# Output projection spread over all buffers and banks and begun beside the last heads, in a two-layer hybrid decoder step on eight cores

## The edit

- **Start.** ScalarE does a one-column copy before the first weight split, right after the vectors have landed, so that its table is loaded then. GpSimd's four DMAs of constants wait for the first low half of the normed x (`n_lo` 1).
- **Gate banks.** Tiles 8 and 9 swap banks and waits: 8 takes banks 6, 7 and waits for the gates, 9 takes banks 4, 5 and waits for the turned new keys.
- **Attention's beginning.** Decode's exponent on ScalarE moves from between two V tiles to behind the last one. The split of unit 1 leaves the last V tile, that of unit 2 leaves the place ahead of v = 0; they move into v = 2 and v = 4. VectorE's decode inverse and diagonal move behind the two biases of v = 0.
- **Output projection.** From unit 3 on the weights use all 6 raw and 7 split slots; each m has a bank of its own (`O1_BANK`); the feeds of units 3 to 6 are ahead of the projection (in v = 2 to 17 and at the head of s7). PE begins it at v = 16 between the value products (`out1_part`), each step waiting for the low half of the head pair that it reads. SyncE loads units 5 and 6 once decode's values are used.
- **Norm rows and FFN.** ScalarE's feeds in s7 stand behind the round's square, VectorE's behind its norm add; unit 5 of the FFN is split ahead of the norm's mean. Four of the eight normed rows are made at step i = 0, four at i = 1.

```diff
-    RS_ = [slot(i, 2, 4, 6) for i in range(N_UNITS)]
-    WS_ = [slot(i, 3, 5, 7) for i in range(N_UNITS)]
+    U_MORE = U_OUT1 + 3
+    RS_ = [slot(i, 2, 4) if i < U_MORE else (1, 0, 2, 3, 4, 5)[(i - U_MORE) % 6] for i in range(N_UNITS)]
+    WS_ = [slot(i, 3, 5) if i < U_MORE else (3, 4, 5, 6, 2, 0, 1)[(i - U_MORE) % 7] for i in range(N_UNITS)]
...
-    OUT_AHEAD = (2, 3, 4, 5, 6, 7, 10, 11)
+    OUT_AHEAD = (7, 8, 9, 10, 11, 11, 11, 11)
...
             if n == 8:
+                pe.wait_ge(g_out, 24)
+            if n == 9:
                 pe.wait_ge(r_kt, KT // 2 + 1)
-            if n == 9:
-                pe.wait_ge(g_out, 24)
...
-        return (4, 6)[n - 8] if n >= 8 else 2 * (n % 2)
+        return (6, 4)[n - 8] if n >= 8 else 2 * (n % 2)
...
         act.wait_ge(v_in, 16)
+        act.activation(SC[:, 0, 0:1], vec[:, V_LAM:V_LAM + 1], ACT.Copy)
         feed_hi(act, 0)
...
-                if i == 0:
-                    for k in range(KT):
+                if i < 2:
+                    for k in range(4 * i, 4 * i + 4):
                         normed(dve, k)
...
-            if t == NT5 - 1:
+            if t == NT5 - 1 and g < 3:
                 feed_hi(act, U_V1 + 2 * g + 3)
...
-            if n == DECODE_AT[-1] + 1:
-                act.wait_ge(b_mn, 1)
-                act.activation(SS[:, :], SS[:, :], ACT.Exp, bias=NMN[:, 0:1], scale=-1.0,
-                               accum_out=DNS[:, 0:1]).then_inc(b_p, 1)
+        act.wait_ge(b_mn, 1)
+        act.activation(SS[:, :], SS[:, :], ACT.Exp, bias=NMN[:, 0:1], scale=-1.0,
+                       accum_out=DNS[:, 0:1]).then_inc(b_p, 1)
...
+    O1_BANK = (7, 0, 1, 2, 3, 4, 5, 6)
+
+    def out1_part(pe, m, ks):
+
+        i, bank = U_OUT1 + m, O1_BANK[m]
+        if ks[0] == 0:
+            pe.wait_ge(w_lo, i + 1)
+            if m == 0:
+                pe.wait_ge(b_lo, 1)
+            elif m < 5:
+                pe.wait_ge(a_red, NU_)
+            elif m < 7:
+                pe.wait_ge(a_pt, NU_)
+            else:
+                pe.wait_ge(a_ev, HP)
+        for k in ks:
+            pe.wait_ge(a_lo, k + 1)
+            pe.matmul(PS[:, bank, 0:2 * CQ], WHS[WS_[i]][:, k * P:(k + 1) * P], AHL[:, k, :], start=(k == 0), stop=False,
+                      skip_group_check=True)
...
+            if v == N_PAIR:
+                out1_part(pe, 0, range(0, 6))
             if heads_out(v) is not None:
                 out(heads_out(v))
             if 1 <= v <= N_PAIR:
                 turn(2 * v - 2)
                 turn(2 * v - 1)
+            if v == N_PAIR:
+                out1_part(pe, 0, (6,))
+                out1_part(pe, 1, range(0, 3))
...
-        feed_hi(act, U_OUT1 + 2)
         for v in range(LAST):
...
+            if v in (2, 4):
+                feed_hi(act, U_OUT1 + v // 2)
+            if v == N_PAIR:
+                act.wait_ge(b_tt, 1)
+                feed_hi(act, U_OUT1 + 4)
...
+            if v in (2, 4):
+                feed_lo(dve, U_OUT1 + v // 2)
             if 1 <= v <= N_PAIR:
                 inverse(v - 1)
             for step in SMP.get(v, ()):
                 sample(*step)
+            if v == N_PAIR + 1:
+                feed_lo(dve, U_OUT1 + 4)
...
     def s7_pe(pe):
-        pe.wait_ge(a_lo, HP)
-        pe.wait_ge(b_lo, 1)
+        out1_part(pe, 1, range(3, 7))
+        out1_part(pe, 2, range(0, 7))
+        for m in range(3):
+            out1_part(pe, m, (7,))
+        for m in range(3, KT):
+            out1_part(pe, m, range(KT))
+
+    def s7_act(act):
+        act.wait_ge(a_o, HP)
+        act.wait_ge(e_vst, 16 * 4)
+        feed_hi(act, U_OUT1 + 6)
         for m in range(KT):
-            if m >= 4:
-                pe.wait_ge(o1_res, m - 3)
-            joint_unit(pe, U_OUT1 + m, AHL, m % 4)
...
+            feed_hi(act, ahead(U_OUT1 + m))
+        feed_hi(act, U_FFN1 + 5)
...
             sample_values(sp, N_VC, 2 * NTC)
-            for i in range(U_OUT1 + 5, U_FFN1):
-                load_unit(sp, i)
-            sp.wait_ge(b_lo, 1)
-            sp.wait_ge(a_lo, HP)
+            sp.wait_ge(b_vu, NTC + 1)
+            load_unit(sp, U_OUT1 + 5)
+            load_unit(sp, U_OUT1 + 6)
+            sp.wait_ge(a_o, HP)
             sp.wait_ge(e_vst, 16 * 4)
-            for i in range(U_FFN1, N_UNITS):
+            for i in range(U_OUT1 + 7, N_UNITS):
                 load_unit(sp, i)
...
+            pool.wait_ge(n_lo, 1)
             for t, name in ((MATS, "c_mats"), (KD, "c_kdec"), (LM, "c_lrumask"), (CAUS8, "c_causal8")):
```

More of the change, by code:

```diff
@@ L290, in build, with slot @@
     PS = ctx.enter_context(nc.psum_tensor("psum", [P, 8, 512], F32))
-    def slot(i, early, late, last):
+    def slot(i, early, late):
         if i < U_FFN0:
@@ L298, in slot @@
             return (i - U_FFN0 + early) % late
-        return (i - U_V1) % early if i < U_FFN1 else (i - U_FFN1 + early) % last
+        return (i - U_V1) % early
     RAWS = [at(f"w_raw{s}", o, [P, UW]) for s, o in enumerate(RAW_AT)]
@@ L1538, in dve_ @@
                 dve.scalar_tensor_tensor(UU[s][:, :], UU[s][:, :], 0.5, U[s][:, :], ALU.mult, ALU.mult).then_inc(f_gg, 1)
-                if i == 0:
-                    for k in range(KT):
+                if i < 2:
+                    for k in range(4 * i, 4 * i + 4):
                         normed(dve, k)
-                        if k:
+                        if k > 4 * i:
                             normed_low(dve, k - 1)
-                    normed_low(dve, KT - 1)
+                    normed_low(dve, 4 * i + 3)
                 feed_lo(dve, ahead(first + 2 * i + 1))
@@ L1864, in heads_out @@
         return (v - 3) // 2 if v >= 3 and v % 2 and v <= N_PAIR + 1 else None
+    o1_half, o1_res, y_dma = sem("out1_half_added"), sem("out1_added"), sem("y_stored")
+    O1_BANK = (7, 0, 1, 2, 3, 4, 5, 6)
[15 more added lines that the diff above has]
+                      skip_group_check=True)
+            mm = pe.matmul(PS[:, bank, 0:CQ_WIDE], WLS[WS_[i]][:, k * P:(k + 1) * P], AHL[:, k, 0:CQ_WIDE], start=False,
+                           stop=(k == KT - 1), skip_group_check=True)
+        if ks[-1] == KT - 1:
+            mm.then_inc(w_mm, 1)
     def s6_pe(pe):
@@ L2094, in sample_values @@
                          a["cache_v"][t][:, half * D // 2:(half + 1) * D // 2]).then_inc(vc_in[n % N_VC], 16)
-    o1_half, o1_res, y_dma = sem("out1_half_added"), sem("out1_added"), sem("y_stored")
     def s7_pe(pe):
-        pe.wait_ge(a_lo, HP)
-        pe.wait_ge(b_lo, 1)
-        for m in range(KT):
-            if m >= 4:
-                pe.wait_ge(o1_res, m - 3)
-            joint_unit(pe, U_OUT1 + m, AHL, m % 4)
-    def s7_act(act):
-        for m in range(KT):
-            feed_hi(act, ahead(U_OUT1 + m))
+        out1_part(pe, 1, range(3, 7))
[8 more added lines that the diff above has]
+        feed_hi(act, U_OUT1 + 6)
+        for m in range(KT):
             act.wait_ge(o1_res, m + 1)
@@ L2112, in s7_act @@
             norm_square(act, NF1, m)
+            feed_hi(act, ahead(U_OUT1 + m))
+        feed_hi(act, U_FFN1 + 5)
     def s7_dve(dve):
+        feed_lo(dve, U_OUT1 + 6)
         for m in range(KT):
             dve.wait_ge(w_mm, DONE["fm", U_OUT1 + m])
-            first, second = halves_of(m % 4)
+            first, second = halves_of(O1_BANK[m])
             dve.tensor_tensor(X[:, m, 0:CQ], X[:, m, 0:CQ], first, ALU.add).then_inc(o1_half, 1)
@@ L2121, in s7_dve @@
             raw_low(dve, NF1, m)
-            if m < KT - 1:
-                feed_lo(dve, ahead(U_OUT1 + m))
             if m:
                 norm_add(dve, NF1, m)
+            feed_lo(dve, ahead(U_OUT1 + m))
+        feed_lo(dve, U_FFN1 + 5)
         norm_mean(dve, NF1)
-        feed_lo(dve, ahead(U_OUT1 + KT - 1))
     with ctx:
```

10 lines of the change are left out of this document (5 added, 5 removed).

## The program it belongs to

```python
for l in range(DEPTH):
    if l % 2 == 0:
        out_p, sr, sl, sc = rec_mixer(rmsnorm(yp, norm_mix[l]), zeros..., *prm)
        out_s, sr2, sl2, sc2 = rec_mixer(rmsnorm(ys, norm_mix[l]), state_ret[i], ..., *prm)
    else:
        q, k, v = att_qkv(rmsnorm(yp, norm_mix[l]), w_in_att[i], q_norm_g[i], k_norm_g[i])
        res = [dilated_band(q, k, v, d, w // d) for (w, d) in PATTERNS]
        o = combine_patterns([r[0] for r in res], [r[1] for r in res])
        out_p = o.reshape(B, T, ATT_HEADS * ATT_DH) @ w_out_att[i]
        # samples: the same with keys and values of a cache of 2048 positions (dilated_gather)
    yp = swiglu_block(yp + out_p, norm_ffn[l], w_ffn_gate[l], w_ffn_up[l], w_ffn_down[l])
    ys = swiglu_block(ys + out_s, norm_ffn[l], w_ffn_gate[l], w_ffn_up[l], w_ffn_down[l])
```

## Baseline

| | us |
|---|---|
| median of 3 runs | 1231.96 (1231.69 to 1315.19) |
| the profiled execution | 1230.54 |
| its span on the slowest core | 1228.8 |
| spans of the eight cores | 1216.2 to 1228.8 |
| PE busy | 1167.6 (95%) |
| PE weight loads busy | 1113.2 (91%) |
| VectorE busy | 667.2 (54%) |
| ScalarE busy | 473.2 (39%) |
| GpSimd busy | 85.3 (7%) |

### Its profile

The page is one execution under the profiler, slowest core; times in us unless marked ns, Lnnn a source line. Parts: engine busy times, 40 slices in busy tenths (PEclk is TensorE's granted clock), DMA queues, the critical chain, the costliest instruction groups (busy, mean ns, idle before and its releaser), DMA issues.

```text
span 1228.8 us, 19991 instructions; the slowest of 8 cores (1216.2 to 1228.8 us)
## 1 busy us (share of the span) xinstructions
PE 1167.6 (95%) x8502; PEld 1113.2 (91%) x8502; DVE 667.2 (54%) x1049; ACT 473.2 (39%) x728; POOL 85.3 (7%) x110
## 2 busy tenths in 40 slices
PE   5999999899999999999999999999899898789998
PEld 5999998767999999999999999999898777689998
DVE  5875477446565444422444544456731354698873
ACT  6554544222442222211222222333422575576651
POOL 0000001000000000000000000012210220022210
PEclk9999999799999999999999999999899898889999
DMA  9211052400332222222222222223275680667781
GB/s 286 83 35 51 19 171 87 130 1 1 99 108 94 70 87 86 83 73 87 69 87 78 78 87 86 69 75 106 90 224 188 191 223 15 222 212 243 232 258 41
DMA packets 38840, 138.94 MB, mean 113 GB/s; under 512 B 5080, under 2 KB 6648, under 8 KB 37984
## 3 DMA queue, kind: packets, MB, share of 16 engines
q1 hardware_dynamic: 34448, 119.31, 31.2%
q0 software_dynamic: 4304, 18.36, 4.8%
HBM read 131.70 MB, written 5.95 MB: 112 GB/s over the span
## 4 chain that ended last, share of the span: by engine, by line
PE 83%; DVE 9%; DMA 3%; ACT 3%; issue 1%; SPq 0%; ACTq 0%; DVEq 0%
PE psum L357 33%; PE psum L1358 12%; PE psum L391 11%; PE psum L368 8%; PE psum L370 4%; DVE w_lo L334 3%; PE psum L1048 2%; PE psum L716 2%; PE psum L1034 1%; ACT w_hi L328 1%; PE psum L690 1%; PE psum L1253 1%; DMA w_raw<-weights 1%; PE psum L1904 1%; PE psum L1880 1%
## 5 line engine op out<-in xcount | busy, mean ns | idle before, releaser
L334 DVE TENSOR_TENSOR w_lo<-w_raw,w_hi 128x1024 fp32r<-128x1024 f32 x192 | 235.0, 1227 | 145.6 <-ACT w_hi L328 143.6
L328 ACT ACTIVATE w_hi<-w_raw 128x1024 fp32r<-128x1024 f32 x192 | 201.3, 1051 | 120.1 <-PE psum L1358 79.4
L357 PE MATMUL psum<-f_hi,w_hi 128*128 128x300 f32 (+1 forms) x896 | 205.4, 305 | 2.1 <-DVE qk_normed L1772 2.1
L357 PE MATMUL psum<-f_hi,w_lo 128*128 128x300 f32 (+1 forms) x896 | 200.8, 299 | 0.0
L357 PE MATMUL psum<-f_lo,w_hi 128*128 128x300 f32 (+1 forms) x896 | 199.7, 298 | 0.0
L357 PEld LDWEIGHTS psum<-f_hi,w_hi 128*128 128x128 f32 x896 | 149.5, 190 | 5.0 <-DVE qk_normed L1772 3.9
L357 PEld LDWEIGHTS psum<-f_lo,w_hi 128*128 128x128 f32 x896 | 149.3, 190 | 0.1
L357 PEld LDWEIGHTS psum<-f_hi,w_lo 128*128 128x128 f32 x896 | 148.5, 190 | 0.0
L368 PE MATMUL psum<-h_queries,w_hi 128*128 128x368 f32 x304 | 87.7, 365 | 4.1 <-DVE ffn_narrow_gate L1522 4.1
L1358 PE MATMUL psum<-ffn_hi,w_hi 128*128 128x300 f32 x352 | 77.3, 301 | 0.0
L1358 PE MATMUL psum<-ffn_hi,w_lo 128*128 128x300 f32 x352 | 77.0, 300 | 0.0
(11 more groups left out here) (329 smaller groups left out, 2238.2 us busy)
## 6 DMA issues: line engine op xcount, KB each, us to landing
w_raw<-weights SPq DMA_DIRECT2D x192, 512.0 KB, 3.9
att_bias<-c_bias POOLq DMA_DIRECT2D x32, 206.2 KB, 7.3
smp_kt<-cache_kt SPq DMA_DIRECT2D x8, 640.0 KB, 7.8
smp_v<-cache_v SPq DMA_DIRECT2D x20, 256.0 KB, 6.4
x_all<-x_all SPq DMA_DIRECT2D x3, 1032.0 KB, 15.3
x_need<-x_need SPq DMA_DIRECT2D x1, 2400.0 KB, 18.8
causal<-c_causal POOLq DMA_DIRECT2D x1, 2400.0 KB, 14.9
x_res<-x_need POOLq DMA_DIRECT2D x1, 2400.0 KB, 11.8
```

Source lines behind the costliest of these rows:

```text
L328: act.activation(WHS[WS_[i]][:, :], RAWS[RS_[i]][:, :], ACT.Copy).then_inc(w_hi, 1)
L334: dve.tensor_tensor(WLS[WS_[i]][:, :], RAWS[RS_[i]][:, :], WHS[WS_[i]][:, :].bitcast(F32), ALU.subtract).then_inc(w_lo, 1)
L357: mm = pe.matmul(PS[:, bank, 0:w], st[s][:, k * P:(k + 1) * P], mv[:, k, c0:c0 + w], start=(n == 0 and x == 0), stop=(n == KT - 1 and x == 2))
```

## Forecast, written ahead of the run

PE, busy 95% of the slowest core's span, was taken as the bound, gains coming only from its idle stretches and half-clock matmuls. Terms -0.9 - 8.6 + 6 - 7.5 = -11.0 from the median 1231.96 gave 1221 us, range 1210 to 1230.

## Measured

The kernel now needs 1.3% less time.

The changed kernel takes 1216.3 us (median of 4 runs, 1215.08 to 1219.41) where the kernel before takes 1233.2 beside it: ratio 0.9871, interval 0.9841 to 0.99, so 1.3% faster. In some executions the cores of one die show a lower granted clock and the time is some per cent longer; ratios and intervals leave these out, medians of all runs do not. The prediction was 1221 (range 1210 to 1230), 0.9% faster. The profiled execution took 1215.08 us.

What follows compares the result with a forecast made beforehand.

Steps and rivals of the forecast that it cites:

- Start, -0.9: PE's first matmul: four constant DMAs no longer take 0.9 us of transfer ahead of x; -0.9 us, the early table load nothing.
- rival 4: Kernel start: x lands before the first weight is split, so the early table load gains 1.3 us; 1219.7 us, chance 0.04.
- Gate banks, -8.6: q/gate stage: tile 8 no longer waits for the new keys, last gate product ends at 228.3 instead of 236.9; -8.6 us.
- The step on who comes last: Gate tile 9: VectorE's last product stands behind a late weight's split, ending at 228.3; -8.6 us, not PE's 9.3.
- First scores and heads, +6: Attention heads: splits at v=2 and v=4 delay the inverse and PE's value product; sum +6.7, taken as +6 us.
- Each idle stretch also costs clock ... I take 2.3 us for each of the two: Heads: after each of two PE waits for the inverse, matmuls run slow, costing a further 2.3 us each.
- Projection and FFN start, -7.5: Output projection to FFN tile 7: weight waits go, VectorE and ScalarE pace the rows; -7.5 us, bounds -4 and -9.5.
- four of the eight normed rows ... move behind the release: Ahead of FFN tile 6: four normed rows of 0.70 us each leave the chain to its release, 2.8 us.
- The slowest core is measured: I take -7.5: Projection and FFN: other cores' weight waits are their own, the new pace is common; -8.1 to -9.4 on core 4 becomes -7.5.
- the first (nothing lost in the heads): Heads: the moved splits cost nothing and the early start is kept, -3 for +6; 1212.0 us, chance 0.17.
- the second (the end does not shorten): Projection and FFN start: the lock step takes what the weight waits gave, -2 for -7.5; 1226.5 us, chance 0.10.
- The third (slower than before): Heads: decode values load late behind projection unit 4's load, three PE waits with clock loss, +12.6; 1233.6 us, chance 0.07.

Runs made afterwards that it cites:

- gates alone: The kernel before with only the banks and waits of gate tiles 8 and 9 swapped; 1221.87 us beside 1231.16, ratio 0.9935.
- inverse-first: The changed kernel with VectorE's low halves at v = 2 and v = 4 moved behind that step's inverse; 1214.22 us, ratio 0.9854.
- no-projection: The changed kernel with output projection, its weight slots, loads and the FFN's normed rows as in the kernel before; 1226.69 us, ratio 0.9949.

## Review

### Why the prediction was right, and where it was not

The forecast was that the kernel gets about 1% faster by gains at three places and a loss in the heads, and that is what the trace shows. Its terms, against what was measured on the mean core:

- **Start, -0.9.** Measured -0.9. The constants were the cause and the table load was not, by the two runs without one or the other; rival 4 falls.
- **Gate banks, -8.6.** Measured -7.8 in the changed kernel and -8.3 alone; with the start the first mask is 8.6 earlier, where some 9.5 was said. The step on who comes last holds on three cores of eight. On cores 1, 5 and 6 the load lands late: on core 1 tile 9's scaling stands behind a split that starts at 225.29, and its product ends at 228.8 (predicted 228.3). There the stage is 6.2 to 6.8 us shorter. On the other five the load landed sooner, the scaling waits for PE (last row below, core 4), retention's first mask comes 1.4 to 3.3 us earlier than on core 1, and the stage is 7.5 to 9.6 shorter. So the term came out as a mix of its two bounds, -6.5 and -9.5.

```profile
225.29 1.23 DVE L335 TENSOR_TENSOR w_lo<-w_raw,w_hi 128x1024 fp32r<-128x1024 f32 x1 [3.36 <-ACT w_hi L329]
226.43 0.78 DVE L831 TENSOR_TENSOR ret_gate<-psum,r_need 128x600 f32<-128x600 f32 x1
227.97 0.78 DVE L841 SCALAR_TENSOR_TENSOR ret_gate<-ret_att,ret_gate 128x600 f32<-128x600 f32 x1 [0.77 <-ACT ret_att L821]
...
223.90 0.78 DVE L831 TENSOR_TENSOR ret_gate<-psum,r_need 128x600 f32<-128x600 f32 x1 [1.08 <-PE psum L358]
```

- **First scores and heads, +6.** Measured -2.0 + 4.9 = +2.9 from before to changed; the heads were to be 5 to 7 longer. Direction and place are right: both inverse waits came on all cores, at the two steps named, 2.1 us (0.8 to 2.7) and 2.55 on the mean core, where 2.3 and 2.6 were worked out. The failed step is "Each idle stretch also costs clock ... I take 2.3 us for each of the two". Behind the first wait the clock fell on three cores of eight, behind the second on two others. Counted to the start of the next value product that cost 3.1, 1.4 and 1.7 us (cores 0, 1, 2) and 1.5 and 1.6 (cores 5, 7): 0.8 and 0.4 on the mean core. The sum did not hold the longer waits for decode values, 2.1 us where they were 0.9. And one of its numbers does not follow: 972.3 + 3.3 is 975.6, not 976.7. The trace does have 4.4 us between the bias and the product (964.4 to 968.7 on core 1), so the number was nearer than its terms. What the heads cost against gates alone is larger (+7.3 - 1.6 in the kernel without the projection), so this term is known only to about 2 or 3 us, the spread of the heads' means.
- **Projection and FFN start, -7.5.** Measured -7.1 on the mean core. The row pace was the limit, with rounds of 3.57 us for the 3.75 estimated. From the last head's low half (1028.8 on core 1) to tile 6 it is 40.5 us, and 40.7 was worked out (1033.7 to 1074.4). Full pace came 48.7 behind that low half (predicted about 50), and the FFN's first tile was spread over 9.0 us by its rows (1046.8 to 1055.7; predicted some 9). One step of this working failed: "four of the eight normed rows ... move behind the release" was counted as a saving of 2.8. The release did come, but the rows were then missing inside tile 6, and with all eight at once the stage is 2.0 us shorter. The working did see the stop inside tile 6; what it got wrong is that the split of the rows pays.

The sum on the mean core is -12.9, where -11.0 was forecast; the heads' term is most of the difference. The rest of the -15.5 between the two profiled executions is in the cores' spread, and that is in part chance. Over 11 executions of the kernel before (beside gates alone) the slowest core stands 5.5 us above the mean of the cores, over the four of the changed kernel 4.6, so about 1 us of it lasts and not the 2.7 of the two profiles; which core is slowest changes from one execution to the next. The mean of the cores falls by 13.2 (1223.6 to 1210.4) over the same executions, as the -12.9 has it; with the 0.9 that is 14.1, and the ratio gives 15.9.

What did become even is the last stage. In the kernel before, the weight waits are a core's own: from the last product to the end core 4 took 197.7 us and core 6 took 191.6. PE's waits for split weights on core 6 of the kernel before are shorter than those of the earlier trace rows:

```profile
PE psum L368 <- DVE w_lo L334: 3.3, 5, 0.8
```

In the changed kernel the eight cores take 185.6 to 188.0 there. So core 4 gains more than the -8.1 to -9.4 worked out for it (197.7 to 186.8), and the mean core 7.1: "The slowest core is measured: I take -7.5" came out near the mean, though its reason was the slowest core.

Of the rivals, the first (nothing lost in the heads) and the second (the end does not shorten) fall by the inverse-first and no-projection runs. The third (slower than before) falls by the result. What is left open is what makes PE wait longer for decode values in the changed kernel.

### What to carry to other kernels

An instruction that is put into an in-order engine's idle time takes the place in its queue, not only the time: look at what stands behind it while it waits for its own operand, and put it behind what another engine is waiting for. That got back 3.1 us of heads here, and taking the splits out of the heads 3.8. Where two engines pass a row back and forth, prepare the operand of the next round on the one while the other is still busy with this one; that took 0.6 us off each round here. On many cores the time is that of the slowest, and one execution's slowest core is in part chance: here two profiles showed 2.7 us from a smaller spread, and all executions together about 1. Judge a change by the mean of its stages over the cores, and the spread by many executions.

### What was not expected

Two idle stretches of the same length, 2.54 and 2.55 us, in the same loop cost different clock on core 1: behind the first the value product took 3.14 us and the granted clock of 965 to 975 was 0.83; behind the second it took 1.71 and the clock of 975 to 985 was 1.00. What PE did ahead of them differs: in the 11 us from 954 to 965 it was busy 7.08 and waited for biases, while from 970 to 975, between the two, it was busy throughout. But that does not explain it, as the other cores show. On core 3 the first stretch is as long and PE was as little busy ahead of it (7.2 of 11 us), and the product takes 1.71; on core 5 PE was busy throughout the 5 us ahead of the second stretch, and the product takes 3.20:

```profile
962.66 1.71 PE L1930 MATMUL psum<-att_pt,att_v 120*64 120x176 f32 x20 [2.55 <-DVE att_rden L2078]
...
979.16 3.20 PE L1930 MATMUL psum<-att_pt,att_v 120*64 120x176 f32 x20 [2.55 <-issue]
```

The length of a stall, even with PE's work ahead of it, did not tell what it cost in clock; what decides it stays open. My 2.3 us, read from one stall on one core, was no price for these: over eight cores the two came to 0.8 and 0.4.
